# Softmax denominators: the reciprocal on VectorE replaced by a logarithm and an exponential on ScalarE

**Profile.** How to read it: one execution, slowest core, us unless ns; L and a number is a source line. 1 busy time by engine, 2 the same in 40 slices (tenths; PEclk the granted TensorE clock), 3 DMA queues, 4 the chain that set the end, 5 groups by cost and what they waited for, 6 DMA issues and landing times.

```text
span 1553.1 us, 25317 instructions; the slowest of 8 cores (1534.3 to 1553.1 us)
## 1 busy us (share of the span) xinstructions
PE 1460.6 (94%) x7088; PEld 641.2 (41%) x7088; DVE 1056.2 (68%) x1726; ACT 863.9 (56%) x1519; POOL 392.1 (25%) x580
## 2 busy tenths in 40 slices
PE   4979899989999999999989999899999899999999
PEld 2434444444434444444433444334433344444444
DVE  3662587578879789888845537898898744336551
ACT  2121266435787756777847644478989586531210
POOL 1111155415511323531101321451110221111110
PEclk9999999999999999999989999999999799999999
DMA  7998988997789697689885797376977197895986
GB/s 136 152 186 135 215 135 142 160 191 124 123 135 152 128 178 138 103 132 152 163 174 100 127 171 142 70 121 118 156 143 170 32 158 124 161 162 139 164 149 149
DMA packets 63062, 221.65 MB, mean 143 GB/s; under 512 B 7120, under 2 KB 7376, under 8 KB 62928
## 3 DMA queue, kind: packets, MB, share of 16 engines
q0 software_dynamic: 53424, 186.34, 73.1%
q1 hardware_dynamic: 9504, 33.70, 6.5%
HBM read 389.55 MB, written 16.78 MB: 262 GB/s over the span
## 4 chain that ended last, share of the span: by engine, by line
PE 72%; DVE 10%; DMA 7%; issue 6%; ACT 3%; POOL 1%; DVEq 0%; SPq 0%; ACTq 0%; POOLq 0%
PE pp L656 17%; PE pp L628 15%; PE pp L640 14%; PE pp L802 6%; DMA xs<-x 3%; PE pp L824 3%; PE pp L789 3%; PE pp L837 3%; PE pp L777 2%; PE pp L709 2%; DMA fw<-ffn_up 2%; PE pp L736 2%; PE pp L755 2%; DVE sc L1293 1%; ACT R L966 1%
## 5 line engine op out<-in xcount | busy, mean ns | idle before, releaser
L628 PE MATMUL pp<-hT,fw 128*128 128x512 bf16 x1408 | 345.3, 384 | 10.2 <-DMA fw<-ffn_up 7.9
L640 PE MATMUL pp<-hT,fw 128*128 128x512 bf16 x1408 | 343.1, 381 | 0.2 <-ACT R L966 0.2
L656 PE MATMUL pp<-gT,fw 128*128 128x512 bf16 x1408 | 329.9, 383 | 12.6 <-DVE gT L1143 8.3
L966 ACT ACTIVATE R<-pp,wabs 128x512 f32<-128x512 f32 (+3 forms) x304 | 182.7, 633 | 52.1 <-DVE sc L1293 24.2
L656 PEld LDWEIGHTS pp<-gT,fw 128*128 128x128 bf16 x1408 | 134.3, 99 | 185.8 <-issue 37.3
L628 PEld LDWEIGHTS pp<-hT,fw 128*128 128x128 bf16 x1408 | 134.9, 99 | 178.8 <-issue 28.7
L1465 POOL DMA_DIRECT2D fw<-ffn_up x176 | 96.4, 548 | 437.2 <-PE pp L640 327.2
L640 PEld LDWEIGHTS pp<-hT,fw 128*128 128x128 bf16 x1408 | 134.8, 98 | 165.7 <-issue 15.4
L1293 DVE SCALAR_TENSOR_TENSOR sc<-R,wsgn,sc 128x512 f32<-128x512 f32 (+3 forms) x266 | 197.0, 756 | 8.5 <-ACT R L966 3.2
L1390 DVE TENSOR_TENSOR E<-E,mT 128x1024 bf16<-128x1024 bf16 x136 | 94.1, 696 | 88.3 <-ACT E L999 87.9
L1146 DVE SCALAR_TENSOR_TENSOR gT<-th,pp 128x512 bf16<-128x512 f32 x128 | 86.1, 681 | 59.0 <-ACT th L885 32.4
(11 more groups left out here) (202 smaller groups left out, 1988.6 us busy)
## 6 DMA issues: line engine op xcount, KB each, us to landing
fw<-ffn_up POOLq DMA_DIRECT2D x176, 512.0 KB, 7.2
fw<-ffn_down POOLq DMA_DIRECT2D x88, 512.0 KB, 8.0
mw<-mix_w POOLq DMA_DIRECT2D x46, 512.0 KB, 9.7
mw<-mix_w POOLq DMA_DIRECT2D x56, 384.0 KB, 8.0
xs<-x SPq DMA_DIRECT2D x32, 512.0 KB, 8.6
x<-xs SPq DMA_DIRECT2D x16, 512.0 KB, 8.4
out<-xs SPq DMA_DIRECT2D x16, 512.0 KB, 5.9
mw<-mix_w POOLq DMA_DIRECT2D x4, 400.0 KB, 7.3
```

Of the source, the lines that this page charges most:

```text
L628: mm = e.matmul(bank(b), lhsT=wv[:, c, :], rhs=hT[:, c, :], start=c == 0, stop=c == 7)
L640: mm = e.matmul(bank(b), lhsT=wv[:, c, :], rhs=hT[:, c, :], start=c == 0, stop=c == 7)
L656: mm = e.matmul(bank(b), lhsT=fslot[i % FW_SLOTS][:, q % 16 * 128:q % 16 * 128 + 128], rhs=gT[:, f, :], start=f == 0, stop=f == 21)
L966: e.activation(out=Rr[r % 3][:, 0:n], in_=bank(step[2 + hp], n), func=AF.Relu, scale=wabs[:, t, 2 * j + hp:2 * j + hp + 1]).then_inc(a_s, 1)
```

**Timings so far.**

- median of 3 runs: 1622.12 us (1553.86 to 1782.07)
- lowest of them: 1553.86 us
- span of the profiled execution: 1553.1 us (slowest core; the others 1534.3 to 1549.5)
- granted TensorE clock, mean by core: 0.982 to 0.988 of full
- busy: PE, DVE, ACT, POOL: 94%, 68%, 56%, 25%
- chain that ended last, by engine: PE 72%, DVE 10%, DMA 7%, issue 6%, ACT 3%

**Task.**

```python
x = x + 0.5 * swiglu(rms_norm(x, ffn1_norm), ffn1_w1, ffn1_w3, ffn1_w2)
h = rms_norm(x, mix_norm)
q, k, v, qi, ki, wi, u, g_attn, g_pool = jnp.split(h @ w_in, SPLIT_POINTS, axis=-1)
# dsa_attention: blocks of 128 queries, the top 256 keys of each query by the indexer's score
logits = jnp.einsum('bqhd,bqkd->bqhk', qb, ks).astype(jnp.float32) * scale
logits = jnp.where(valid[:, :, None, :], logits, -jnp.inf)
p = jax.nn.softmax(logits, axis=-1)
y_attn = jnp.einsum('bqhk,bqkd->bqhd', p, vs)
merged = sigmoid(g_attn) * (y_attn @ proj_attn) + sigmoid(g_pool) * (y_pool @ proj_pool)
x = x + merged @ w_out
x = x + 0.5 * swiglu(rms_norm(x, ffn2_norm), ffn2_w1, ffn2_w3, ffn2_w2)
```

**Modification.** ScalarE reads the sums from PSUM with the function Ln where it copied them, and then takes Exp of -1 times the result in place, in `rcp`. That is 1 / sum. The reciprocal on VectorE and its step in VectorE's order go. The two multiplications stay where they stood in that order, and wait for ScalarE's exponential. The orders of the other engines and the PSUM banks are as before.

```diff
--- before
+++ after
@@ make_threads, attend_pv @@
-            yield [("pv", e - 1)], ("fin", t, 0), [("act", 1.2), ("dve", 3.4)], None
+            yield [("pv", e - 1)], ("fin", t, 0), [("act", 4.4)], None
@@ ORDER["dve"]: the first of the two letters "k" of each of the 16 tiles goes; first lines of it that differ @@
-        "jajjjejaejfjhfejajeefjaefekkefjaeffjhhafeekahjfkefbeheenfbenffennenfbfhfekbkhnhenngeegghgggehggkggggggggkgeegggeggeeejjjjagjgejjejjjajjjgjjagjeefjfjja"
+        "jajjjejaejfjhfejajeefjaefekefjaeffjhhafeeahjfkefbeheenfbenffennenfbfhfebkhnhenngeegghgggehggggggggggkgeegggeggeeejjjjagjgejjejjjajjjgjjagjeefjfjjajejg"
...
@@ scalar @@
-                    e.activation(out=rcp[0:64, :], in_=bank(b0)[64:128, :], func=AF.Copy).then_inc(a_sum, 1)
-                    e.activation(out=rcp[64:128, :], in_=bank(b1)[0:64, :], func=AF.Copy).then_inc(a_sum, 1)
+                    e.activation(out=rcp[0:64, :], in_=bank(b0)[64:128, :], func=AF.Ln).then_inc(a_sum, 1)
+                    e.activation(out=rcp[64:128, :], in_=bank(b1)[0:64, :], func=AF.Ln).then_inc(a_sum, 1)
+                    e.wait_ge(a_sum, 3 * t + 2)
+                    e.activation(out=rcp, in_=rcp, func=AF.Exp, scale=-1.0).then_inc(a_sum, 1)
@@ vector @@
-                elif kind == "fin" and step[2:] == (0,):
-                    t = step[1]
-                    e.wait_ge(a_sum, 2 * t + 2)
-                    e.reciprocal(out=rcp, in_=rcp).then_inc(v_c, 1)
-                    c += 1
-                    marks["rcp"] = c
                 elif kind == "fin":
                     t = step[1]
                     if t and t % 4 == 0:
                         e.wait_ge(p_pa, 2 * t)
-                    e.wait_ge(v_c, marks["rcp"])
+                    e.wait_ge(a_sum, 3 * t + 3)
```

More of the change, by code:

```diff
@@ L343 @@
         "ddddddddnnnnnnnnEEeeEeEEeeggEgeEEeEeEegEgeEgegggEeEeEeeEegEddEedgeEgggddegdEggeEedEegggednnnegeefggennennegggengggggeggeggggggggeeddgdfgddeaddgjegjdje"
-        "jajjjejaejfjhfejajeefjaefekkefjaeffjhhafeekahjfkefbeheenfbenffennenfbfhfekbkhnhenngeegghgggehggkggggggggkgeegggeggeeejjjjagjgejjejjjajjjgjjagjeefjfjja"
-        "jejgjjfjjeagejfeejjjfjafjfjffjaeejfjjajejfjiejiifiijihjihiejijfhjfiiffjihjjhffjhieijifijiijikiijfeiiikjjhjjijifjiijffidhdhjdijjfdjhdiihdfedbfkehdkfhbh"
-        "efhebfhfnnfhfhenbnnhhnegnngkgkheggeggEhgehhggggggggEeheghgggdkgdgdaededgjegkejjdajjgjjgjdjeajjjjdjjeejjjgejjjgjjajjfjjjjefjjajjejjejfjjajejejjfaejejej"
@@ L347 @@
[L347 to L350, removed]
@@ L351 @@
-        "ehehhhhehhhekkeiiiiiiiiiiiiiiiiininidnidnindidnidnindddEeEEeeEEeEeEeEeEeeEeEeEEeeEeEeEEeEeeEeEEeeEeeeeeeeee"
+        "jajjjejaejfjhfejajeefjaefekefjaeffjhhafeeahjfkefbeheenfbenffennenfbfhfebkhnhenngeegghgggehggggggggggkgeegggeggeeejjjjagjgejjejjjajjjgjjagjeefjfjjajejg"
+        "jjfjjeagejfeejjjfjafjfjffjaeejfjjajejfjiejiifiijihjihiejijfhjfiiffjihjjhffjhieijifijiijiiijfeiiikjjhjjijifjiijffidhdhjdijjfdjhdiihdfedbfehdkfhbhefhebf"
+        "hfnnfhfhenbnnhhnegnnggkheggeggEhgehhggggggggEeheghgggdgdgdaededgjegkejjdajjgjjgjdjeajjjjdjjeejjjgejjjgjjajjfjjjjefjjajjejjejfjjajejejjfaejejejfajjfjff"
@@ new lines @@
+        "fifijjjieijeefijjinjiinijjnjfjjiijihnijjejjifihfiifjhijjihjinjjifjjjhihjenhjjfjjjjhhjefjjkhjejjjjhjefjenjhihfnhehiejhfhhffejehefjiijfifEiiekdheheifhde"
+        "feeeihefiheebhdheeehhdbeffeedfhddbheeedehbkhehnehhehnnegghhnennggnegghehgnhghgggggggggeegggekggaejjgjjgejjjajjjjjagejjgeejajjjjjjjjajjejjejjajjejfjfjg"
+        "jcjeafcjjjecjjfjccjajjgjcfjejjjfjfjjfjejejcjijjijjjjijjfifeicjijjijjfjiehjejjjjijjijfijejijjehjeijifjhjjefjhjhjfjhjfehjjjhjfjejhjjhjjejjfhjjjhjhjjijji"
+        "ejjhekjjhefjejjhhjfhjjhhjjjiiiihdifidhhidfihfhhdbdfdhddkhbhnnnnhnnnnhbhjjeefehefbeheehfhhceefeehhcefehEeefcfcefehheeeceehcchkhcheehhhheehehhhhehhhekei"
@@ L352 @@
+        "iiiiiiiiiiiiiiiininidnidnindidnidnindddEeEEeeEEeEeEeEeEeeEeEeEEeeEeEeEEeEeeEeEEeeEeeeeeeeee"
     ),
```

**Effect.** Run time stayed within half a per cent, up by 0.42%.

| | before | after |
|---|---|---|
| median | 1553.98 us | 1559.62 us (1558.63 to 1562.45) |
| ratio | 1 | 1.0042, 95% interval 1.0029 to 1.0055 |
| span of the profiled execution, slowest core | 1553.1 us | 1558.6 us |
| busy: PE, DVE, ACT | 1460.6, 1056.2, 863.9 us | 1453.0, 1003.3, 890.2 us |
| ScalarE table loads | 57 | 70 |

The kernel is slower by 6.5 us (0.42% of 1554). The granted clock does not explain it: the median of each die is 0.987 and 0.987 in the profiled execution before, 0.987 and 0.986 after. The median of before is 1553.98 here, where it was 1622.12 ahead of the prediction, because some executions of a program on all 8 cores are slowed on whole dies and three further runs of before were not; the ratio leaves such runs out.

What follows compares the result with a forecast made beforehand. It took TensorE, busy 94% of the span, to bound the kernel. VectorE's 7.9 us gain less ScalarE's 2.7 us gave about 5 us, taken as 4: from 1553.86 to 1550 us, range 1535 to 1620 us.

Steps and rivals of the forecast that it cites:

- VectorE's relief: 16 reciprocals, 53.6 us, taken off VectorE give 7.9 us, by its 10% of the chain over 68% busy.
- The amount of work moved to ScalarE: For each of 16 tiles, an exponential of 0.6 us and two table loads, 2.57 us: 51 us added on ScalarE.
- The price of that work: The added 51 us of ScalarE, charged by its chain share over its busy share (3 / 56), costs 2.7 us.
- The way to the other side: ScalarE, held 3.2 us longer per tile, delays later steps; 2 us passed to TensorE each, 1586 us; 5% slower by over 2%.
- The latency from the last product to the quotient: At each tile, about as it was: 1.2 + 3.35 us before, 1.2 + 2.57 + 0.6 us after.

**Why the prediction was wrong.**

The prediction had the kernel faster by 4 us, 1550 us; it measured 1559.62 us, slower by 6.5 us (ratio 1.0042). **The main cause is ScalarE's table loads.** With the same three instructions on ScalarE and no loads (all made copies) the kernel took 1549.49 us, 0.996 of before; the loads make the difference of 12.7 us (10.1 us by the medians). With loads added to the kernel before, and its reciprocals kept, it became slower by 9.3 us.

- **VectorE's relief, 7.9 us: right in size.** The step charged the 53.6 us by VectorE's share of the chain of waits over its share of busy time. With the reciprocals left out and nothing in their place the kernel took 1547.08 us, 8.7 us less than before (0.9944, interval 0.9923 to 0.9965; 6.4 us by the medians). The same rule of averages missed widely for ScalarE, so its agreement here may be luck; no run tells.
- **The amount of work moved to ScalarE, 51 us: too high.** It assumed up to two loads for each tile, 32 in all. The profile shows 70 loads where 57 were, so 13 more. Six of 16 logarithms find their table loaded, and the exponential never loads one. ScalarE's busy time grew by 26.3 us.
- **The price of that work, 2.7 us: this is the step that failed, and it turned the sign.** It took ScalarE's share of the chain, 3%, over its busy share of 56%, 5 us of time for 100 us of work. In the runs 13 loads, 16.7 us of ScalarE, cost 12.7 us of time, some three quarters of their length. A ratio of averages can be right only for work that lies as the engine's other work lies. Here each load stands at one fixed place in ScalarE's order, and at several of the 16 places the steps right behind it are those that TensorE waits for. At query tile 4 a load, two logarithms, the exponential and a load for the gate's Tanh hold that Tanh back by 3.3 us, and TensorE, which had not waited there, waits 2.27 us. The load for the Tanh is there only because the logarithm displaced the table; before, a load stood behind the Tanh and cost TensorE no wait. In the chain of waits that ended last seven loads stand, 9.0 us, where none stood.
- **The way to the other side: right in kind.** It was that ScalarE, held up inside its fixed order, delays what TensorE needs; it named the exponentials of the next scores and the counts of the search, while the traces show a gate's Tanh at tile 4 and a Silu at tile 0. It was priced at 2 us for each of 16 tiles, 32 us in all, 1586 us, and kept as a rival with 5% for a loss over 2%. The measured cost is uneven: the traces part by 3.6 us at tile 0 and about 3 us at tile 4 in the mean over the cores, by one to two at tiles 8, 12 and 15, and by little at the others. With only tiles 0 and 4 put back the kernel took 1553.9 us, 0.9998 of before.
- **The latency from the last product to the quotient: too high, and beside the point.** It was put at 4.4 us on ScalarE; at tile 4 the trace has 1.28 + 1.3 + 0.63, 3.2 us. On the slowest core the multiplication by `rcp` waited three times for 8.1 us in all, but TensorE waited for the result once, 0.4 us.

The 6.5 us by the runs: -8.7 us for VectorE, +2.5 us for the third instruction (not resolved: the intervals overlap), +12.7 us for the loads. These are steps between four measured kernels, so they add up to 6.5 us by construction, and the sum confirms nothing by itself. What supports the loads' share independently is the kernel of before with loads alone, 9.3 us slower. That the loads cost 12.7 us without the reciprocal on VectorE and 9.3 us with it lies within the intervals, and what part of that is real stays open.

That some of these places are full of ScalarE work could be read before. Busy time in four stretches of the kernel before, on core 2 (columns: stretch, length, busy PE, PEld, DVE, ACT, POOL, clock, DMA share, GB/s):

```profile
226.00:256.00 30.00, 30.00 (x151) 13.36 (x150) 22.34 (x42) 23.26 (x47) 15.23 (x19) 1.00 0.95 146
466.00:486.00 20.00, 20.00 (x96) 8.52 (x95) 16.96 (x28) 15.33 (x29) 4.20 (x8) 1.00 0.99 154
740.00:775.00 35.00, 34.98 (x175) 14.33 (x174) 30.09 (x47) 30.45 (x56) 4.76 (x9) 1.00 0.85 149
1150.00:1165.00 15.00, 14.89 (x77) 5.88 (x76) 14.25 (x18) 14.55 (x26) 1.60 (x3) 1.00 0.72 144
```

And in two where a logarithm also got a load, tiles 5 and 10, but no step shows:

```profile
500.00:520.00 20.00, 19.54 (x102) 8.82 (x101) 19.21 (x32) 12.72 (x24) 6.11 (x11) 1.00 0.46 101
885.00:905.00 20.00, 20.00 (x108) 9.73 (x107) 10.20 (x13) 10.57 (x16) 9.47 (x14) 1.00 1.02 169
```

Around tiles 0, 4, 8 and 12 ScalarE is busy 78, 77, 87 and 97% against 56% over the span, and TensorE is full; around tiles 5 and 10 ScalarE is busy 64 and 53%. After, the first four stretches have 27.14, 17.63, 32.95 and 13.23 us of TensorE: 1.7 to 2.9 us less in each, though the work in them has also shifted by some microseconds. The busy share is a hint and no rule: around tile 15 (1375 to 1395 us) ScalarE was busy 23% only, and the traces still part there by about 1 us. The load of tile 10 even stands in the chain of the slowest core, so a place in the chain is not a price either. No run was made that shows why the loads at the other tiles cost little.

**What to carry to other kernels.**

Before a function is added to ScalarE, list which functions run before and behind it in its order: each change of table took 1.283 us here, and the function behind may need a load too, or a load may move ahead of it, that it did not need before. Price such a load at each place by the slack of what stands right behind it, not by the engine's mean share of busy time or of the chain. To see where a small loss arises, subtract the start times of the same instructions core by core; steps that all cores share point to the change. The offset that is there before the change first acts belongs to the start, and what differs from core to core behind it is not to be read from one execution. To find out whether the added work stands on the path, look also for it in the chain that ended last, stretch by stretch: a list of its longest pieces leaves out one of 1.28 us.

**What the runs showed of the hardware.**

- The logarithm and the exponential share a table: none of the 16 exponentials behind a logarithm has a load. At tile 10 on core 2 the load ahead of the logarithm (894.34 us) also serves the exponentials of the scores behind it, whose own load, at 898.54 us before, is gone. Of the other two loads that these exponentials no longer have (28 to 25), the gates' Tanh took the place. By the Trainium skill, "ScalarE: Activation LUTs", section "Table sets: the hidden batching unit", one set holds both; the trace agrees.
- That table does not serve the Tanh. Before, the Tanh of the gates (L1024, L1035) had no load at all, whether it ran between exponentials or behind a Silu; after, it has three, one of them right behind the exponential at tile 4, and a Tanh of the feed-forward block (L887) has one. The load ahead of the Tanh at tile 4 then serves the exponentials at 480.04 us too. So the exponential runs from two tables here, and which of them is loaded depends on its neighbours.
- A load takes 1.283 us and no more: at tile 4 the exponential ends at 475.29, the load starts at 475.30, and the Tanh starts at 476.60, 0.02 us after the load's end. The Trainium skill, "ScalarE: Activation LUTs", section "What ACT_TABLE_LOAD costs", puts 1.38 us of drain beside the same 1.283 us; no such time is seen here, and the measurement decides.
- In this program a load does not use the wait ahead of it. The ten loads for logarithms come behind 6.5 us of idle time that TensorE's last `pv` product ended (the row L1006 ACT_TABLE_LOAD, 6.6 <-PE pp L789 6.5): ScalarE waits first and then loads.
